# Another order of TensorE's work in the state-space stage of a two-block model

## What was changed

The order on TensorE alone is changed. `ada(8)` goes between `gather(0)` and `gather(1)`; `ada(9)` and `tapped(3)` go between `gather(1)` and `gather(2)`; `ada(10)` goes between `gather(2)` and `gather(3)`; `tapped(2)` goes between `from_states(0)` and `from_states(1)`. The waits stay in front of what they guarded, and no instruction is added or left out.

```diff
             turn(3)
-            ada(8)
-            ada(9)
             pe.wait_ge(g_kept_act, 8)
             pe.wait_ge(g_kept_dve, 8)
             gather(0)
+            ada(8)
             gather(1)
-            ada(10)
+            ada(9)
+            tapped(3)
             pe.wait_ge(run_read, 4)
             gather(2)
+            ada(10)
             gather(3)
-            tapped(3)
             ada(11)
             from_states(0)
-            from_states(1)
             pe.wait_ge(ada_copied, 1)
             tapped(2)
+            from_states(1)
             pe.wait_ge(run_read, 8)
```

## What the kernel has to compute

```python
# mixer (s5_mixer), cut
u = (h @ w_in).reshape(bsz, seq, SSM_GROUPS, SSM_CH)
bu_re = einsum('bsgc,gpc->bsgp', u, bbar_re)      # and bu_im
xs_re, xs_im = associative_scan(combine, (a_re, a_im, bu_re, bu_im))
y = einsum('bsgp,gcp->bsgc', xs_re, c_re) - einsum('bsgp,gcp->bsgc', xs_im, c_im) + d_skip * u
z = gelu(y)
z = z * sigmoid(z @ w_glu)
return z @ w_out
# modulation (second_block), cut
mod_x = silu(c) @ w_ada + b_ada                   # 1024 x 6144 weights
mod_c = silu(c_ctx) @ w_ada + b_ada
```

## Where the time went without the edit

| what | value |
|---|---|
| median of 3 runs | 2924.92 us (2924.56 to 2925.31) |
| profiled execution, own time / span | 2924.9 / 2923.1 us |
| TensorE busy, share of the span | 2860.6 us, 98% |
| VectorE / ScalarE busy | 69% / 55% |
| granted TensorE clock, mean of the span | 0.993 |
| granted clock from 95 to 100 us | 0.66 |
| granted clock in the other stretches from 20 to 170 us | 1.00 |
| on TensorE, one `tapped` / `from_states(0)` and `(1)` together | 4.29 / 3.78 us |

### Profiler output for the unedited kernel

One profiled execution on the slowest core, in us unless ns is written; L12 is line 12 of the kernel. 1 busy time (PEld: TensorE's weight loads), 2 busy tenths in 40 slices (PEclk: granted clock), 3 DMA queues, 4 the chain that ended last, 5 costly groups with the idle time before them and its releaser, 6 DMA issues.

```text
span 2923.1 us, 41333 instructions
## 1 busy us (share of the span) xinstructions
PE 2860.6 (98%) x14988; PEld 2298.1 (79%) x14988; DVE 2014.3 (69%) x2250; ACT 1603.7 (55%) x1749; POOL 543.3 (19%) x479
## 2 busy tenths in 40 slices
PE   8999999998999999999999899999999999999999
PEld 4688888765888888876788688888888888888887
DVE  8642234587622336836753799999999999999998
ACT  5342323346522324434632677777777777777775
POOL 1012100113012000003100222222222222223221
PEclk9999999998999999999999999999999999999999
DMA  8422221220122322110022799999999999999995
GB/s 349 170 86 112 101 97 76 91 89 30 65 95 87 130 87 94 58 72 1 1 87 87 287 403 388 386 386 386 386 386 386 385 382 384 385 383 383 380 385 219
DMA packets 88923, 638.87 MB, mean 219 GB/s; under 512 B 10448, under 2 KB 11664, under 8 KB 26096
## 3 DMA queue, kind: packets, MB, share of 16 engines
q1 hardware_dynamic: 78592, 599.97, 52.4%
q0 software_dynamic: 9936, 36.75, 4.7%
q10 hardware_dynamic: 288, 0.65, 0.1%
HBM read 611.28 MB, written 26.05 MB: 218 GB/s over the span
## 4 chain that ended last, share of the span: by engine, by line
PE 53%; DVE 1%; issue 0%; ACT 0%; SPq 0%; DMA 0%; POOL 0%; ACTq 0%; DVEq 0%
PE banks L263 15%; PE banks L265 15%; PE banks L264 15%; PE banks L2170 1%; PE banks L3350 1%; PE banks L3210 1%; PE banks L3332 1%; PE banks L2285 1%; PE banks L2159 1%; PE banks L2186 1%; PE banks L2308 1%; DVE arena_rounded L3229 1%; PE banks L2296 0%; DMA arena_rounded<-bias_dram 0%; PE banks L3316 0%
## 5 line engine op out<-in xcount | busy, mean ns | idle before, releaser
L3229 DVE TENSOR_TENSOR arena_rounded<-arena,arena_rounded 128x2048 fp32r<-128x2048 f32 x420 | 951.0, 2286 | 88.9 <-ACT arena_rounded L3225 88.9
L3225 ACT ACTIVATE arena_rounded<-arena 128x2048 fp32r<-128x2048 f32 x420 | 801.6, 1918 | 207.5 <-PE banks L265 133.1
L263 PE MATMUL banks<-arena_rounded,operand_rounded 128*128 128x512 f32 (+1 forms) x2064 | 817.2, 396 | 2.7 <-DVE small_rounded L3521 1.3
L264 PE MATMUL banks<-arena_rounded,operand_rounded 128*128 128x512 f32 (+1 forms) x2064 | 801.6, 388 | 0.0
L265 PE MATMUL banks<-arena_rounded,operand_rounded 128*128 128x512 f32 (+1 forms) x1504 | 583.1, 388 | 0.0
L263 PEld LDWEIGHTS banks<-arena_rounded,operand_rounded 128*128 128x128 f32 x2064 | 387.8, 188 | 82.6 <-issue 3.1
L264 PEld LDWEIGHTS banks<-arena_rounded,operand_rounded 128*128 128x128 f32 x2064 | 388.2, 188 | 76.7 <-issue 1.0
L265 PEld LDWEIGHTS banks<-arena_rounded,operand_rounded 128*128 128x128 f32 x1504 | 282.4, 188 | 58.7
L263 PE MATMUL banks<-operand_rounded,arena_rounded 128*128 128x512 f32 (+2 forms) x712 | 266.5, 374 | 0.1
L264 PE MATMUL banks<-arena_rounded,arena_rounded 128*128 128x512 f32 (+1 forms) x688 | 266.0, 387 | 0.0
L265 PE MATMUL banks<-operand_rounded,arena_rounded 128*128 128x512 f32 (+2 forms) x712 | 264.3, 371 | 0.0
(11 more groups left out here) (519 smaller groups left out, 3855.0 us busy)
## 6 DMA issues: line engine op xcount, KB each, us to landing
arena<-in_gate SPq DMA_DIRECT2D x140, 1024.0 KB, 7.8
arena<-in_up SPq DMA_DIRECT2D x140, 1024.0 KB, 7.8
arena<-in_down SPq DMA_DIRECT2D x140, 1024.0 KB, 6.1
arena<-in_dense SPq DMA_DIRECT2D x62, 2048.0 KB, 7.6
arena<-in_dense SPq DMA_DIRECT2D x6, 1024.0 KB, 5.1
small<-in_rows SPq DMA_DIRECT2D x7, 512.0 KB, 7.7
resid<-in_x SPq DMA_DIRECT2D x4, 512.0 KB, 8.1
expert_sums<-operand SPq DMA_DIRECT2D x4, 512.0 KB, 3.8
```

What stands on the lines that cost most here:

```text
L263: nc.tensor.matmul(out, left[0], right[0], start=start, stop=False)
L264: nc.tensor.matmul(out, left[0], right[1], start=False, stop=False)
L3225: nc.scalar.activation(high[q % NHI], raw[:, q, :], ACT.Copy).then_inc(high_ready, 1)
L3229: nc.vector.tensor_tensor(low[q], raw[:, q, :], high[q % NHI].bitcast(F32), ALU.subtract).then_inc(low_ready, 1)
```

## Measured

About level: a run takes 0.38% more time than it did.

The changed kernel takes 2938.26 us (median of 7 runs, 2936.21 to 2942.20), against 2925.31 us for the kernel before beside it (7 runs). The ratio is 1.0038, with a 95% interval of 1.0027 to 1.0049: slower by 13 us by the medians. The profiled execution took 2938.26 us with a span of 2936.4 us.

The account below looks back on a forecast made before the run. TensorE's order was taken to bound 83 to 127 us; its product times and the late load put the transpose at 134.5 instead of 127.25, 7.3 us later, reaching the end nearly whole: 2932.0 us, range 2925.0 to 2936.0.

Parts of the forecast that it names:

- 7.3 of them were forecast: Transpose behind the affine columns: predicted at 134.5 us instead of 127.25, 7.3 us later.
- leaves TensorE idle for 2.2 us: Before gather(0): ada(8) and ada(9) no longer fill the time until VectorE's last copy at 85.2; TensorE idles 2.2 us.
- VectorE's second half of the scan would slip by 4.5 us: After gather(3): it ends at 111.4 instead of 106.9, so VectorE's second half starts 4.5 us later.
- its late weights: Before ada(11): load issued only when ada(10) ends at 107.5, takes 7.6 us, so ada(11) starts at 115.1.
- the chain through from_states(1), with_input(1), gelu, splits and affine columns: From from_states(1)'s end at 124.7, the later steps add 9.8 us, putting the transpose at 134.5.
- the slip would reach the end nearly whole: After the transpose: what follows depends on it, so its 7.3 us delay should reach the kernel's end nearly whole.
- the clock, entered as a gain: ada(10) and gather(1)'s slower end: some 2 us come back if full products between the batches hold the clock.
- 3.9 us a gather and 1.8 an ada: TensorE's new order: product times used to add up the stretch, alongside 4.2 us a tapped.
- the 1.05 us of "issue": TensorE's new order: a 1.05 us issue gap, added to the product times up to gather(3).
- strongest other way: Issue gap vanishes, load lands early, later stages absorb the slip; only the clock's 2 us count: 2923 us; no separate chance.
- The rival that fell: Filling experiment: small-product batches lower the clock by themselves; gather(0) stays 7.1 us, time 2938.3 us; no chance given.

## Afterwards

### Why the direction was right and the size too small

**Main cause.** The change opens two waits on TensorE, and the granted clock halves behind both. In the trace, the transpose behind the affine columns comes 13.1 us later than before: 7.3 of them were forecast from the new order, the other 5.9 are what the two falls of the clock cost, less a pause of 1.05 us that went. The larger price is that of the first. Behind its 2.12 us of idle time gather(0) and ada(8) took 10.62 us; with that time filled with products of zero weights (which can't shorten the wait, only keep the engine at work) they took 5.96. With ada(10) put ahead of gather(2) and from_states(1) ahead of tapped(2) as well, the kernel took 2928.56 us with the filling and 2934.97 without. These 6.4 us are the price of leaving the idle time unfilled, by the medians of ten runs each, and the slowest with it is faster than the fastest without; the one trace without the filling, of the fastest of its ten runs, shows less, a transpose 2.5 us later.

Two more costs were found. Leaving the load late cost 1.8 us beside the other edits (2930.32 against 2928.56, not clear of noise; the transpose came 1.9 us later), and putting from_states(1) ahead of tapped(2), alone, brought 4.1 (2934.14 against 2938.26); that edit was not left out of the set of three. The three edits together took 9.7 of the 13 us back, and the time can't be told from that of the kernel before (ratio 1.0000, 0.9990 to 1.0011), though its transpose still comes 4.1 us later (131.37 against 127.25), with VectorE's later scan.

**Right: the waits and the path.** The prediction said that moving ada(8) and ada(9) behind the wait for VectorE's copies leaves TensorE idle for 2.2 us; it was 2.12. It said that VectorE's second half of the scan would slip by 4.5 us; with the clock held, by the three edits, it slipped by 4.1. It said that ada(11) would wait for its late weights, some 3.7 us by its times; it was 3.50, with a load of 7.4 us where 7.6 was assumed. It named the chain through from_states(1), with_input(1), gelu, splits and affine columns, 9.8 us long; it took 9.6 (130.77 to 140.39). It said that the slip would reach the end nearly whole; 13.1 us at the transpose became 13.3 in the span.

**Wrong: the clock, entered as a gain.** The prediction counted on "some 2 us" back if full products between the batches held the clock, and it priced every product of the new order at full clock, 3.9 us a gather and 1.8 an ada. It never asked what the idle time that it had just computed would do to the clock. Behind that idle time gather(0) took 7.09 us and ada(8) 3.53, so gather(1) ended at 99.8 instead of the predicted 95.8. That is 4.0 us; it would have been 5, but the 1.05 us of "issue" that the prediction carried over did not come. Behind the load's wait, ada(11) and from_states(0) took 3.36 and 2.28 us, together 1.9 more than priced. The two make the 5.9 us between the forecast transpose at 134.5 and the measured one at 140.4. (The prediction's own terms add up to 95.95 and, for the end of from_states(1), to 124.9 instead of its 95.8 and 124.7; that is too little to matter.) A third fall, behind the wait for the affine columns, stretched the gating product from 13.94 to 15.33 us. Forecast was a slip of 7.3 us; measured were 13.1 at the transpose and 14.6 at the output projection. The prediction's strongest other way, 2923 us by the clock's gain alone, fails on the same step.

**The rival that fell.** The gain that the prediction counted on needs long batches of small products to pull the clock down by themselves, and wider ones between to hold it. With the idle time filled, gather(0) and ada(8) ran at a granted clock of 1.00 in the same order (4.04 and 1.92 us); without the filling they ran at 0.50 nearly throughout (7.09 and 3.53). So what stood before them decided here, not their own size alone. In the kernel before, TensorE had stood still for 1.05 us at 92 us when the clock fell between 95 and 100; whether that pause brought the fall was not tried.

**Effects don't add singly.** Filling the idle time alone brought 2.7 us by the medians (some 4 by the ratios to the kernel before beside each, 1.0024 against 1.0038). The same filling was worth 6.4 once load and order were out of the way. In the one trace of the kernel with the filling alone, the work that came 4 us sooner met a load that took 9.8 us and waited 5.96 for it. That length was chance in part: the same load took 8.0 us in the kernel that differs only behind ada(11). Whether the other nine runs met as long a load is not shown.

### What to carry to other kernels

When a reordering makes TensorE wait, price the wait twice: once as idle time, and once as the work behind it at the lower clock, as a risk and not as a certainty. Before work that feeds a wait is moved behind it, look at what it was covering: here two 1.8 us products hid a copy on another engine, and leaving open the gap of 2.1 us that they had covered cost 6.4 us. A transfer that is issued when a product ends moves with that product, so follow what each moved product releases, and judge an edit by leaving it out of the full set as well as by making it alone.

### What the runs showed of the hardware

The clock fell behind short waits: behind 2.12 us in the kernel after, and in other kernels of this study behind 1.59 us ahead of the first gather and 1.30 us ahead of ada(11), which then took 3.57 us instead of 1.92. It did not fall behind every wait of this length: in the kernel before, TensorE stands still for 1.35 us ahead of the last products of from_states(3), and in the kernel with only the idle time left unfilled for 1.70 us ahead of the transpose, and the clock is 1.00 in the windows behind both. When it falls, and how long it stays down, varies from one execution to the next of nearly the same code. Behind the unfilled wait (1.59 to 2.36 us) the first gather took 7.09, 6.46, 5.02 and 4.80 us in four kernels that don't differ up to there. With the load and the order put right, ten runs without the filling spread over 10.7 us, ten with it over 4.0; the kernel before itself spread over 14.3 us in 31 runs.

The Trainium skill, on the page "TensorE: Matmul & The Clock Gate", section "Loop structure matters more than you think", says that the loop nest decides whether products stay at the full clock, and shows a wait for a DMA as what drops it. The traces agree, with 3.36 us for the ada behind the load's wait, and add that a wait for another engine's copy does the same, with 7.09 us for the gather behind it.

The load of 2 MB for ada(11) took from 7.4 us (the kernel after) to 9.8 us (with the idle time filled), with no other load of weights under way beside it in either.
